# Folding the far-corner mask of the chunked attention into the score matmul, and splitting a PSUM copy between VectorE and ScalarE

## The diff under test

The mask matmuls of C go. Five extra rows of queries and keys carry the same mask: row r of the queries holds -30000 for the newer half of the tiles that are r-1 modulo 5, and row r of the keys holds 1 for the older half of the tiles that are r modulo 5. A sixth row of zeros covers the last of B's rows. Within a band of five tiles only the pair 4 apart meets in the same row. The rows are loaded by DMA from the SP queue (Corner), where GpSimd's memsets were. Queries in C now lie as in B, a tile for each head; VectorE copies the first head's half of queries and keys, and ScalarE the second head's half (a new Keep branch). TensorE waits for both halves before it reads them, and before it reuses the PSUM bank.

```
@@ tensor, Score of C
                     w.wait_ge("kept", (it.l, "C", it.p, 1, 3))
+                    w.wait_ge("kept half", (it.l, "C", it.p, 1, 3))
                     w.wait_ge("biasc", it.l, it.n)
-                    w.wait_ge("zero c", it.l, it.s)
+                    w.wait_ge("corner", it.l, it.s)
...
-                            if k1 == 4:
-                                mm(e, PS[base + hh][:, off + wd - 128:off + wd], identb[:, :], mask4[:, :], fresh[hh], True, True)
-                                fresh[hh] = False
...
-                                   QK[it.s][0][:, m0 * 128:m0 * 128 + wd], fresh[hh], True, True)
+                                   QK[it.s][hh][:, m0 * 128:m0 * 128 + wd], fresh[hh], True, True)
@@ tensor, bank
+                if (b, n - 1) in halves:
+                    w.wait_ge("bank half", b, n - 1)
@@ scalar
+            elif t is Keep and it.stage == "C" and it.i < 2:
+                w.wait_ge("proj", it.key)
+                e.activation(out=QK[it.s][2 * it.i + 1][HS[1], sl(it.g)], in_=PS[it.bank][HS[1], :], func=AF.Copy,
+                             scale=0.125 if it.i == 0 else 1.0).then_inc(
+                    *s_kepta.up(("kept half", it.key), ("bank half", it.bank, it.bn)))
@@ vector, Keep
-                elif it.stage == "B" or it.i == 1:
+                else:
...
-                    for hh in range(2):
+                    for hh in range(2 if it.stage == "B" else 1):
...
-                else:
-                    i = e.tensor_scalar(out=QK[it.s][0][:, sl(it.g)], in0=ps[:, :], scalar1=0.125, scalar2=None, op0=ALU.mult)
@@ gpsimd: the ZeroC branch (two memsets of 32 rows) is removed
@@ sync
+            elif t is Corner:
+                w.wait_ge("set read", it.l, it.n - 2)
+                for (i, r0, a0) in [(0, 64, 0), (1, 0, 0), (2, 64, 6), (3, 0, 6)]:
+                    e.dma_start(out=QK[it.s][i][r0:r0 + 6, :], in_=corner_d[a0:a0 + 6, :]).then_inc(
+                        *s_corner[it.s].up(("corner", it.l, it.s)))
@@ tables
+    corner = np.zeros((12, S), np.float32)
+    pos = np.arange(S)
+    for r in range(5):
+        corner[r] = np.where(((pos // 128 + 1) % 5 == r) & (pos % 128 >= 64), NEG, 0.0)
+        corner[6 + r] = np.where((pos // 128 % 5 == r) & (pos % 128 < 64), 1.0, 0.0)
```

More of the change, by code:

```diff
@@ L55 @@
 ZeroA = namedtuple("ZeroA", "l after")
-ZeroC = namedtuple("ZeroC", "l n s")
+Corner = namedtuple("Corner", "l n s")
 Aug = namedtuple("Aug", "l n s p")
@@ L254, in pair_filler @@
             if p < 2:
-                self.put(ZeroC(l, i + 1, 1 - s))
+                self.put(Corner(l, i + 1, 1 - s))
         if l == 0 and i < 4:
@@ L625, in build @@
     mask0_d = din("mask0", [128, 256], BF16)
-    mask4_d = din("mask4", [128, 128], BF16)
+    corner_d = din("corner", [12, S], BF16)
     augc_d = din("augc", [6, S], BF16)
@@ L650, in build @@
     mask0 = sb("mask0", [128, 256], BF16)
-    mask4 = sb("mask4", [128, 128], BF16)
     onesb = sb("onesb", [128, 128], BF16)
@@ L702, in build @@
     s_aug = [signal("aug_in%d" % i, 16) for i in range(2)]
+    s_corner = [signal("corner_in%d" % i, 16) for i in range(2)]
     s_cumd = signal("cum_out", 16)
@@ L722, in build @@
     s_keep = signal("kept")
+    s_kepta = signal("kept_act")
     s_zero = signal("zeroed")
@@ L747, in build @@
     s_fin = signal("final")
+    halves = {(it.bank, it.bn) for it in work.items if type(it) is Keep and it.stage == "C" and it.i < 2}
     def mm(e, o, l_, r_, st, sp, shared=False):
@@ L1139, in vector @@
                             i = e.tensor_copy(out=o, in_=ps[HS[hh], :])
-                        if hh == 0:
+                        if hh == 0 and it.stage == "B":
                             i.then_inc(*s_keep.up(("kept first", it.key)))
-                else:
-                    i = e.tensor_scalar(out=QK[it.s][0][:, sl(it.g)], in0=ps[:, :], scalar1=0.125, scalar2=None, op0=ALU.mult)
                 i.then_inc(*s_keep.up(("kept", it.key), ("bank", it.bank, it.bn)))
@@ L1305, in gpsimd @@
                 e.memset(VA[:, :, 64:65], 1.0).then_inc(*s_zero.up(("zero a", it.l)))
[L1306 to L1311, removed]
     def sync(e):
@@ L1329, in sync @@
                      (alibi[:, :, :, :].rearrange("p a h q -> p (a h q)"), alibi_d[:, :]),
-                     (mask0[:, :], mask0_d[:, :]), (mask4[:, :], mask4_d[:, :]))
+                     (mask0[:, :], mask0_d[:, :]))
             elif t is LoadX:
@@ L1421, in _const_tables @@
     mask0[:, 0:128] = np.where((s >= 64) & (q < 64), NEG, 0.0)
-    mask4 = np.where((s < 64) & (q >= 64), NEG, 0.0)
+    corner = np.zeros((12, S), np.float32)
[3 more added lines that the diff above has]
+        corner[6 + r] = np.where((pos // 128 % 5 == r) & (pos % 128 < 64), 1.0, 0.0)
     augc = np.concatenate([-np.ones((3, S), np.float32), np.ones((3, S), np.float32)], 0)
     return dict(identb=identb, trimask=trimask, alibi=alibi.reshape(128, -1).astype(bf),
-                mask0=mask0.astype(bf), mask4=mask4.astype(bf), augc=augc.astype(bf))
+                mask0=mask0.astype(bf), corner=corner.astype(bf), augc=augc.astype(bf))
 def _prep_shared(inp):
```

## What the kernel has to compute

```
CHUNK = 64; C_PREV_CHUNKS = 8
def chunk(n):
    qc = q[n*64 : n*64+64]                    # queries of one chunk
    kc = kp[n*64 : n*64 + 9*64]               # own chunk and 8 before (kp is padded in front)
    sc = einsum('bqhd,bshd->bhqs', qc, kc) * scale + bias
    sc = where(valid, sc, NEG_INF)
    return einsum('bhqs,bshd->bqhd', softmax(sc), vc)
```

## The kernel as it stood

| | before |
|---|---|
| time, median of 3 runs | 2528.54 us (2525.93 to 2645.97) |
| profiled execution | 2530.69 us |
| its span, slowest core | 2528.9 us |
| TensorE (PE) busy | 2451.5 us, 97% |
| VectorE (DVE) busy | 1046.5 us, 41% |
| ScalarE (ACT) busy | 927.9 us, 37% |
| GpSimd (POOL) busy | 294.0 us, 12% |
| chain that ended last | PE 92%, DVE 2%, DMA 2% |

### Profiler output for the unedited kernel

The page is one execution under the profiler, slowest core; times in us unless marked ns, Lnnn a source line. Parts: engine busy times, 40 slices in busy tenths (PEclk is TensorE's granted clock), DMA queues, the critical chain, the costliest instruction groups (busy, mean ns, idle before and its releaser), DMA issues.

```text
span 2528.9 us, 47007 instructions; the slowest of 8 cores (2516.1 to 2528.9 us)
## 1 busy us (share of the span) xinstructions
PE 2451.5 (97%) x17944; PEld 1297.0 (51%) x17944; DVE 1046.5 (41%) x1837; ACT 927.9 (37%) x1256; POOL 294.0 (12%) x351
## 2 busy tenths in 40 slices
PE   4999999999999999999999999999999999999997
PEld 1466766744444444444445666766444444444443
DVE  2664343344446223142366444344444451323326
ACT  3577765532225210101245767555222351011112
POOL 3310010000003100001130100000000110000002
PEclk9999999999999999999999999999999999999999
DMA  9334323112234652534441111121222532222214
GB/s 214 63 46 62 57 44 64 27 25 41 41 48 115 103 78 40 78 59 63 97 119 29 17 23 23 33 58 26 36 40 42 134 51 34 42 34 42 42 26 133
DMA packets 66920, 148.37 MB, mean 59 GB/s; under 512 B 6592, under 2 KB 19456, under 8 KB 64272
## 3 DMA queue, kind: packets, MB, share of 16 engines
q0 software_dynamic: 55664, 99.76, 26.8%
q1 hardware_dynamic: 11040, 45.61, 5.5%
HBM read 228.12 MB, written 16.97 MB: 97 GB/s over the span
## 4 chain that ended last, share of the span: by engine, by line
PE 92%; DVE 2%; DMA 2%; issue 1%; ACT 1%; POOL 0%; DVEq 0%; POOLq 0%; ACTq 0%
PE ps L754 79%; PE ps L753 13%; DMA sb_WS<-wada 1%; DMA sb_WS<-win 1%; ACT sb_HT L997 1%; DVE sb_W L1139 0%; DVE sb_TMPF L1103 0%; DVE sb_XT L1094 0%; DVE sb_RCP L1196 0%; DMA sb_WS<-wfi 0%; ACT sb_TMPF L978 0%; DVE sb_W L1130 0%; DVE sb_W L1143 0%; ACT sb_RS L985 0%; ACT sb_PT L1027 0%
## 5 line engine op out<-in xcount | busy, mean ns | idle before, releaser
L754 PE MATMUL ps<-sb_HT,sb_WS 128*128 128x512 bf16 (+1 forms) x5760 | 1344.5, 382 | 19.0 <-ACT sb_HT L997 5.5
L754 PEld LDWEIGHTS ps<-sb_HT,sb_WS 128*128 128x128 bf16 (+1 forms) x5760 | 552.8, 98 | 673.1 <-issue 59.2
L1027 ACT ACTIVATE sb_PT<-ps 128x1024 bf16<-128x1024 f32 x392 | 401.0, 1024 | 232.8 <-PE ps L753 226.2
L754 PE MATMUL ps<-sb_W,sb_WS 128*128 128x512 bf16 x1920 | 418.3, 379 | 0.6 <-DVE sb_W L1263 0.6
L1061 ACT ACTIVATE sb_TMPF<-ps 128x512 f32<-128x512 f32 x176 | 104.7, 597 | 696.5 <-PE ps L754 696.4
L1263 DVE TENSOR_TENSOR sb_W<-ps,sb_TMPF 128x512 bf16<-128x512 f32 x176 | 121.4, 691 | 484.6 <-PE ps L754 472.3
L754 PEld LDWEIGHTS ps<-sb_W,sb_WS 128*128 128x128 bf16 x1920 | 187.5, 98 | 226.9 <-issue 2.4
L753 PE MATMUL ps<-sb_W 128*128 128x512 bf16 (+3 forms) x1088 | 258.0, 327 | 4.1 <-DVE sb_W L1139 2.2
L1256 DVE SCALAR_TENSOR_TENSOR sb_XT<-ps,sb_modT,sb_XT 128x512 f32<-128x512 f32 x256 | 186.4, 748 | 153.9 <-PE ps L754 153.2
L1055 ACT ACTIVATE sb_TMPF<-ps 128x512 f32<-128x512 f32 x184 | 109.9, 597 | 355.8 <-PE ps L754 348.3
L753 PEld LDWEIGHTS ps<-sb_W,sb_PT 128*128 128x128 bf16 x3792 | 179.5, 97 | 78.4 <-issue 13.4
(11 more groups left out here) (87 smaller groups left out, 1438.7 us busy)
## 6 DMA issues: line engine op xcount, KB each, us to landing
sb_WS<-wada POOLq DMA_DIRECT2D x48, 512.0 KB, 8.7
sb_WS<-wfi POOLq DMA_DIRECT2D x44, 512.0 KB, 6.2
sb_WS<-wmg POOLq DMA_DIRECT2D x48, 384.0 KB, 5.7
sb_WS<-win POOLq DMA_DIRECT2D x54, 256.0 KB, 4.3
sb_WS<-wfo POOLq DMA_DIRECT2D x24, 512.0 KB, 6.0
sb_XT<-x SPq DMA_DIRECT2D x5, 2048.0 KB, 14.5
xs<-sb_XT SPq DMA_DIRECT2D x4, 2048.0 KB, 8.2
sb_XT<-xs SPq DMA_DIRECT2D x4, 2048.0 KB, 16.6
```

Source lines behind the costliest of these rows:

```text
L754: return e.matmul(o, lhsT=l_, rhs=r_, start=st, stop=sp)
L1027: i = e.activation(out=PTF[:, pp * 1024:(pp + 1) * 1024], in_=PSA[:, base * GS:(base + 2) * GS], func=AF.Exp)
```

## Forecast, written ahead of the run

TensorE was taken to set the pace in mixer C, busy 48.46 of 50 us. From 2528.5 us, 10.6 for the masks and a microsecond or so for the copies came off: about 2517 us, range 2510 to 2525.

## Timing with the edit

About level: a run takes 0.47% less time than it did.

The changed kernel takes 2515.38 us (median of 6 runs) where the kernel before takes 2528.48 us beside it; the ratio is 0.9953, 95% interval 0.9941 to 0.9966. The profiled execution took 2518.09 us, its span 2516.6 us. (Some executions of most kernels here were disturbed and took 2550 us and more; the ratios leave those out.)

The account below looks back on a forecast made before the run.

Parts of the forecast that it names:

- The price of a mask: Mixer C, TensorE's path: each of 192 removed mask matmuls holds TensorE for 0.055 us, 10.6 us in all.
- the faster release of a PSUM bank by two engines: Mixer C, TensorE's waits for copies: splitting the copies between VectorE and ScalarE gains 1 or 2 us at most.
- late exps: Mixer C: ScalarE's copies may cost 1 or 2 us; with none of 38 us hidden, 2556 us; chance of slower 0.01.
- ScalarE had room: 64 copies, 38 us, mostly fit between exps; ScalarE rises from 75% to some 85% in last B pair, about 60% in C.
- the corner costs TensorE nothing: Mixer C's score matmuls: they keep their columns and 128 rows, so the added mask rows cost TensorE 0 us.
- GpSimd's memsets against the small corner loads: Query and key tiles of C: both come one pair ahead, off the path; no time was counted for either.

## Looking back

### Why the prediction was right

**The main cause.** The change took 11.9 us out of two stretches around mixer C, from 539.3 to 527.4 us, and the kernel went from 2528.5 to 2515.4 us. (The first stretch is C and the merge after it in layer 0, the second nearly all of C in layer 1.) The main cause is the removal of 192 matmuls of 128 columns from the path of a TensorE that was busy for 530.4 of those 539.3 us: with the copies already split between VectorE and ScalarE, taking the masks out and loading the corner rows instead shortens the stretches from 536.5 to 527.4, 9.1 us. The other 2.8 us come from the split of the copies, which with all masks in place shortens the stretches from 539.3 to 536.5.

**The price of a mask held.** The prediction took 0.055 us for each mask from the spacing of matmul starts, not the 0.219 us that a record lasts, and made 10.6 us of 192. With every mask issued twice TensorE was busy for 10.6 us more, 0.055 us each. The stretches grew by 9.3 us, because TensorE's idle time, most of it waits for copies, fell by 1.3 us. The Trainium skill, "TensorE: Matmul & The Clock Gate", section "Back-to-back issue gap", gives 81 ns for a matmul of 128 columns in a sustained stream and about 56 ns for an isolated one; by the first, 192 would be an estimated 15.6 us. The trace does not agree with the first: here a stream in which every matmul has its own weight load runs at 0.055 us.

**The term that was mis-sized is the copies.** The prediction gave the faster release of a PSUM bank by two engines 1 or 2 us at most, from TensorE's wait of 1.0 us for key copies, with late exps perhaps costing as much. The split alone gained 2.8 us: the waits for key copies went, 1.0 us in each layer, and the rest is 0.9 us less busy time of TensorE. Nothing was lost on exps: TensorE waited 0.6 us for an exp in C before and 0.6 us after, and no instruction waits for ScalarE's new copies. ScalarE had room: over the last B pair it went from 45.19 to 49.93 of 60 us busy (83%, forecast some 85%), in layer 1's stretch from 79.16 of 148.0 to 93.22 of 142.2 (66%, forecast about 60%).

**A cost that the prediction did not see, and that the split hides.** The prediction had it that the corner costs TensorE nothing. The corner rows need a query tile per head, since each head's tile must carry the mask rows beside its own 64. Copied by VectorE alone, that turns one copy of 128 rows into two of 64, and a copy of 64 rows takes as long as one of 128: 0.67 and 0.68 us at the same place in the two kernels. The Trainium skill, "VectorE: DVE Perf Modes", section "Why tensor_reduce can't reduce along partition axis", says that VectorE streams along the free dimension and every partition is a lane of its own; the trace agrees, 0.67 us for 64 lanes and 0.68 for 128. With the queries copied in two and nothing else changed, the stretches grew by 4.5 us, 4.3 of it TensorE idle, and the transpose after a query group waited 1.01 us for the bank where it had waited 0.46. The corner with all copies on VectorE therefore gained only 3.9 us, a ratio of 0.9980. Put together in this order: two query copies +4.5, masks out and corner in -8.4, half of the copies to ScalarE -8.0; the sum is -11.9.

**So the total was right partly by two errors of opposite sign.** The forecast of 2517 us lies 1.6 us above the measured 2515.4. Masks were counted at 10.6 us where their removal returned 9.1 with the copies split and 8.4 with all of them on VectorE. In both cases TensorE's busy time fell by 9.8 to 9.9 us, and its idle time rose, by 0.7 and 1.5 us: with the steps shorter, TensorE waited longer for copies (for the value copies 3.4 us in the two stretches instead of 2.8, in the split case). The split was counted at about 1 us where it returned 2.8 on its own, and 8.0 when the corner needed it.

**What stays open.** GpSimd's memsets against the small corner loads were not tried apart; neither shows as a wait of TensorE in C. Why the split alone took 0.9 us from TensorE's busy time is not shown.

### What to carry to other kernels

When TensorE sets the pace, count a small matmul at the spacing of matmul starts in the timeline, and folding a mask into spare rows of a matmul that runs anyway returns nearly that (here the spacing was 0.055 us, and removal gave back 0.044 to 0.047 us of time for each). But follow what the fold asks of the operands: a tile per head made two query copies out of one, and with all copies on VectorE the fold gained 3.9 us; with half of each copy on a second engine that had idle time, the two together gained 11.9. Two parts of a change may be worth little apart (3.9 and 2.8 us) and more together, so each has to be tried with the other and without it.

### What the runs showed of the hardware that was not expected

- Splitting a PSUM copy by partitions on one engine buys nothing: VectorE took 1.40 us for two copies of 64 x 512 and 0.68 us for one of 128 x 512. Split over two engines, VectorE took 0.67 us for its 64 rows and ScalarE 0.592 us for the others.
- A stretch between two fixed instructions repeats far better than the total: layer 1's stretch of 142.2 us repeats within 0.1 us on the cores of one execution, while the time until B's first causal mask differs by 5.7 us between cores of the same execution (166.6 us on core 5, 172.3 on core 3). A change of 0.1% can be read in a stretch where it can't be read in the total, as long as the granted clock stays at 1.00 all through it.
- A short fall of TensorE's granted clock can hide in a long row. With every mask issued twice, the row of 397.7 us on core 3 reads 1.00, and inside it the clock is 0.50 (1.2 GHz) from 525 to 528 us, which goes with 1.7 us more TensorE busy time than on core 1. The fall came just after waits of 0.64 and 1.26 us at the end of C. With only the queries' half on ScalarE, core 3 had the same two waits, 0.64 and 1.26 us, and stayed at 1.00, while six other cores fell. The rows don't show what decides it.
